# Tile 0's choices and table rows from the query units on, query weights split by ScalarE and VectorE, rows spread over the slots

## What was changed

The query units join the stream of U: ScalarE makes their high and VectorE their low parts, in a stream of 32 + 256 + 8 slots, and GpSimd stops splitting after the output projection. The loops over heads are written out. Tile 0's choices for heads 0 and 1 and its first 32 rows (3 in 2 slots, in three places) are done in the query slots from 7 and 10 on; the other 224 rows come 8 in 9 slots, the other 24 groups of choices 4 pieces in 5 slots, and the scatters 28 in 25 slots. The scale and shift of the first layer norm on the token-major copy moves from ahead of U into slots 4 to 9. The products of a query unit with the keys stand between the halves of the next unit. The weights of the first V chunk are all loaded after the first gate block.

```diff
+SLOTS = Q_HALVES + 8 * CHUNKS + 8
+FIRST_ROWS = 2 * K * HEADS
+THREE = 36
...
+GROUPS = [(0, 0), (0, 1)]
+for _n in range(24):
+    if _n in (1, 5, 9, 12, 16, 19):
+        GROUPS.append((0, sum(t == 0 for t, _ in GROUPS)))
+    elif _n >= 22:
+        GROUPS.append((1, _n - 22))
+    else:
+        _q = sum(t >= 2 for t, _ in GROUPS)
+        GROUPS.append((2 + _q % 2, _q // 2))
+SECOND_GROUPS = [m for m, (t, _) in enumerate(GROUPS) if t >= 2]
...
+def rows_by(x):
+    if x < 10:
+        return 0
+    if x < Q_HALVES:
+        return min(2 * K, 3 * (x - 9) // 2)
+    return min(FIRST_ROWS, 2 * K + 8 * (x - Q_HALVES + 1) // 9)
+def pieces_by(x):
+    first = 0 if x < 7 else min(8, 4 * (x - 6))
+    second = 0 if x < 12 else min(8, (x - 12) // 2 + 1)
+    rest = 0 if x < Q_HALVES else min(8 * 24, 4 * (x - Q_HALVES + 1) // 5)
+    return first + second + rest
...
+def place_of(r):
+    return r % 3 if r < THREE else (r - THREE - 1) % 4
...
+            def fetch_before(u):
+                for m in range(len(GROUPS)):
+                    at = 6 if m == 0 else 8 if m == 1 else -(-(piece_slot(m - 2, 0) + 2) // 2) + 3
+                    if at == u:
+                        fetch_keys(m)
+            for u in range(NW, KT + 4 * CHUNKS):
+                fetch_before(u)
+                sp.wait_ge(halves_done, H_STREAM + 2 * (u + 1 - NW))
+                sp.dma_start(wslot[u % NW], w_units[U_PQ + u] if u < KT else u_units[u - KT]
+                             ).then_inc(w_landed[u % NW], 16)
...
-            for s in range(3):
-                load_v(0, s)
...
             for n in range(2):
                 sp.wait_ge(scattered[n], 16 * K * HEADS)
             sp.wait_ge(chosen_all, 1)
             sp.wait_ge(p_stored, 16 * 2)
             load_ab(0, 0)
-            load_v(0, 3)
+            for s in range(NW):
+                load_v(0, s)
...
+            def high(n, slot, landed):
+                act.wait_ge(halves_done, H_STREAM + max(n - 3, 0) if isinstance(n, int) else H_STREAM + n - 3)
+                half = slot % 2
+                if half == 0:
+                    act.wait_ge(w_landed[slot // 2], landed)
+                act.activation(hi4[:, slot % 4, :], wslot[slot // 2][:, half * HALF:(half + 1) * HALF], ACT.Copy
+                               ).then_inc(hi_done, 1)
+            def stream_high(x):
+                high(x, x % 8, 16 * (U_PQ // NW + x // 8 + 1))
+            for x in range(4):
+                stream_high(x)
...
+            def small_work(x):
+                for g in range(HEADS):
+                    ahead = 3 if g == 0 else 1
+                    if x == row_slot(2 * K * g + K - 1) + ahead:
                         act.wait_ge(dots_done, g + 1)
                         act.activation(act_g, act_u, ACT.Gelu_apprx_tanh).then_inc(gelu_out, 1)
-                    first = isinstance(g, int) and g == 0
-                    if k % 8 == 7 and (k < 31 or first):
-                        softmax((1 if first else 3 * g + 2) + k // 8)
-                    if last and k == 26:
-                        high_ab(0, 0)
-                    if last and k == 29:
-                        high_ab(1, 1)
-            u_slots(0)
-            with act.Fori(1, HEADS - 1) as g:
-                u_slots(g)
-            u_slots(HEADS - 1, True)
+                for m in range(len(GROUPS)):
+                    if x == piece_slot(m, 4) + (4 if m == 0 else 2):
+                        softmax(m)
+            for n in range(KT):
+                stream_high(2 * n + 4)
+                if n:
+                    peer_s(n - 1, (n - 1) % 2)
+                small_work(2 * n + 4)
+                stream_high(2 * n + 5)
+                peer_q(n, n % 2)
+                small_work(2 * n + 5)
+            for x in range(Q_HALVES + 4, SLOTS):
+                stream_high(x)
+                if x == Q_HALVES + 4:
+                    peer_s(KT - 1, 1)
+                if x % 8 == 3 and x >= Q_HALVES + 11:
+                    c = (x - Q_HALVES - 11) // 8
+                    products_out(c, (c + 1) % 2)
+                small_work(x)
+                if x == SLOTS - 11:
+                    high_ab(0, 0)
+                if x == SLOTS - 3:
+                    high_ab(1, 1)
...
-            with pool.Fori(1, U_PEER // NW) as r:
+            with pool.Fori(1, U_PQ // NW) as r:
...
+            def row(r):
+                if r == THREE:
+                    for n in range(2):
+                        pool.wait_ge(key_stored[n], 16 * HEADS)
+                elif r >= 3:
+                    pool.wait_ge(row_used, r - 2 if r < THREE else r - 3)
+                n = r % (2 * K)
+                idx = st_u[:, n:n + 1] if n < K else st_v[:, n - K:n - K + 1]
+                gather(gslot[place_of(r)], peer_u if n < K else peer_v, idx, g_landed[place_of(r)])
...
+            def scatter_slot(n):
+                q = n // K
+                return max(piece_slot(SECOND_GROUPS[q], 7) + 1, Q_HALVES + 10 + 25 * n // 28)
...
+            for r in range(FIRST_ROWS):
+                if r % (2 * K) == 0:
+                    pool.wait_ge(staged_u, r // (2 * K) + 1)
+                if r == 2:
+                    pool.wait_ge(rows_free, 1)
+                if r % (2 * K) == K:
+                    pool.wait_ge(staged_v, r // (2 * K) + 1)
+                if r >= NG:
+                    stores = scatters_before(stores, row_slot(r - NG))
+                row(r)
+            pool.wait_ge(staged_u, HEADS + 1)
+            for j in range(NG):
+                late(j, j, st_u[:, j:j + 1])
+                stores = scatters_before(stores, row_slot(FIRST_ROWS + j - NG))
+            stores = scatters_before(stores, SLOTS)
...
             for k in range(KT):
+                if k % 5 == 0:
+                    low(k // 5, k // 5)
                 dve.wait_ge(h_copied, k + 1)
                 dve.tensor_copy(src_high[:, k, :], raw_h[:, k % 8, :]).then_inc(h_high, 1)
                 dve.wait_ge(h_high, k + 1)
                 dve.tensor_tensor(src_low[:, k, :], raw_h[:, k % 8, :], src_high[:, k, :].bitcast(F32),
                                   ALU.subtract).then_inc(h_split, 1)
...
+            def first_rows(x):
+                for r in range(rows_by(x - 1), rows_by(x)):
+                    g, n = r // (2 * K), r % (2 * K)
+                    if n < K:
+                        dot(r, n)
+                    if n == K - 1:
+                        dve.drain().then_inc(dots_done, 1)
+                    if n == 9:
                         dve.tensor_copy(st_v, st_u)
                         dve.drain().then_inc(staged_v, 1)
-                    if last and k == 23:
-                        dve.drain().then_inc(chosen_all, 1)
-                    if k >= K:
-                        if k == K:
-                            weigh_first(g)
-                        add_row(32 * g + k, k % NG, k - K, acc0)
-                    if last and k == 24:
-                        stage_values(0)
-                        stage_second(0, slice(0, 8))
-                        stage_second(0, slice(8, 16))
-                        dve.sem_inc(staged_u, 1)
-                    if last and k == 25:
-                        mult_ab(0, 0)
-                    if last and k == 27:
-                        low_ab(0, 0)
-                    if last and k == 28:
-                        mult_ab(1, 1)
-                    if last and k == 30:
-                        low_ab(1, 1)
-            u_slots(0)
-            with dve.Fori(1, HEADS - 1) as g:
-                u_slots(g)
-            u_slots(HEADS - 1, True)
+                    if n == K:
+                        weigh_first(g)
+                    if n >= K:
+                        add_row(r, n - K)
+            def choices(x):
+                for n in range(pieces_by(x - 1), pieces_by(x)):
+                    m, piece = n // 8, n % 8
+                    t, h = GROUPS[m]
+                    choose(m, m % 2, 16 * (m // 2 + 1), piece, t, h)
+            for x in range(4, SLOTS):
+                low(x, x % 8)
+                if x == 4:
+                    dve.wait_ge(rows_landed, 16)
+                    dve.tensor_scalar(col[:, 0:1], base[:, HEADS:HEADS + 1], 1.0 / EXPERTS, None, ALU.mult)
+                    finish_tok(0)
+                    dve.tensor_scalar(col[:, 1:2], col[:, 0:1], float(P), None, ALU.add)
+                if x in (5, 6):
+                    finish_tok(x - 4)
+                if x == 9:
+                    finish_tok(3)
+                    dve.tensor_scalar(acc0, h_tok[:, 0, :], ALPHA, None, ALU.mult)
+                    dve.drain().then_inc(rows_free, 1)
+                first_rows(x)
+                choices(x)
+                if x == piece_slot(SOFT_U - 1, 7):
+                    dve.drain().then_inc(chosen_all, 1)
+                if x == max(row_slot(FIRST_ROWS - K - 1), piece_slot(SOFT_U - 2, 7)) + 1:
+                    stage_values(0)
```

(154 more changed lines are left out.)

84 lines of the change are left out of this document (13 added, 71 removed).

## The program it belongs to

```python
def peer(x, w_pq, sub_keys, peer_u, peer_v):
    def block(xb):
        q = (xb @ w_pq).reshape(PEER_TOKEN_BLOCK, PEER_HEADS, 2, PEER_HALF)
        s1 = jnp.einsum('thd,hnd->thn', q[:, :, 0], sub_keys[:, 0])
        s2 = jnp.einsum('thd,hnd->thn', q[:, :, 1], sub_keys[:, 1])
        v1, i1 = lax.top_k(s1, K)
        v2, i2 = lax.top_k(s2, K)
        cand = (v1[..., :, None] + v2[..., None, :]).reshape(PEER_TOKEN_BLOCK, PEER_HEADS, K * K)
        vs, ci = lax.top_k(cand, K)
        e1 = jnp.take_along_axis(i1, ci // K, axis=-1)
        e2 = jnp.take_along_axis(i2, ci % K, axis=-1)
        expert = e1 * N_KEYS + e2
        gates = jax.nn.softmax(vs.astype(jnp.float32), axis=-1)
        u = peer_u[expert]
        act = jax.nn.gelu(jnp.einsum('thkd,td->thk', u, xb))
        return jnp.einsum('thk,thkd->td', gates * act, peer_v[expert])
    return lax.map(block, xt).reshape(B, S, D)
# around it: h = layer_norm(ALPHA * h + mix); h = layer_norm(ALPHA * h + peer(h))
```

## Baseline

| | us |
|---|---|
| time, median of 3 | 3186.87 (3185.84 to 3187.15) |
| profiled execution: its time | 3188.19 |
| profiled execution: its span | 3186.3 |
| TensorE matmul busy | 2834.2 (89%) |
| VectorE busy | 2239.5 (70%) |
| ScalarE busy | 850.1 (27%) |
| GpSimd busy | 1980.8 (62%) |
| low parts of U and V, 512 x 1221 ns | 621.0 |
| first slot of U; first matmul of V | at 1024; at 2303 |

### Its profile

One profiled execution on the slowest core, in us unless ns is written; L12 is line 12 of the kernel. 1 busy time (PEld: TensorE's weight loads), 2 busy tenths in 40 slices (PEclk: granted clock), 3 DMA queues, 4 the chain that ended last, 5 costly groups with the idle time before them and its releaser, 6 DMA issues.

```text
span 3186.3 us, 38915 instructions
## 1 busy us (share of the span) xinstructions
PE 2834.2 (89%) x13536; PEld 2440.2 (77%) x13536; DVE 2239.5 (70%) x2997; ACT 850.1 (27%) x997; POOL 1980.8 (62%) x1093
## 2 busy tenths in 40 slices
PE   7999989999899999989999989988387988898885
PEld 6888778788688988988888888887365766676674
DVE  5006744510701899888989898988588988898889
ACT  1004400000111333333333333332133333343332
POOL 5666645466554478888888888888654434443531
PEclk9999999999999999999999999999699999999998
DMA  5222272142233899999999999998788998898896
GB/s 206 92 94 98 95 277 79 66 185 92 73 107 102 347 352 347 350 344 349 349 354 348 357 345 356 347 356 294 267 320 345 386 346 341 340 384 340 353 378 249
DMA packets 231951, 861.30 MB, mean 270 GB/s; under 512 B 56272, under 2 KB 135248, under 8 KB 138960
## 3 DMA queue, kind: packets, MB, share of 16 engines
q0 software_dynamic: 96256, 402.90, 34.9%
q1 hardware_dynamic: 88944, 400.58, 33.9%
q10 hardware_dynamic: 46688, 57.03, 5.0%
HBM read 809.97 MB, written 50.46 MB: 270 GB/s over the span
## 4 chain that ended last, share of the span: by engine, by line
PE 27%; DVE 24%; DVEq 19%; issue 12%; DMA 7%; POOL 6%; ACTq 2%; ACT 1%; POOLq 1%; SPq 0%
DVE lo L1056 6%; PE psum L1244 5%; PE psum L1246 4%; PE psum L1245 4%; PE psum L1264 3%; PE psum L1266 3%; PE psum L1265 3%; DVE rows L1067 3%; DVE vg L1067 3%; POOL gate_d L654 2%; DVEq L1011 2%; DVEq L1021 2%; DVEq L1028 2%; DMA work<-products,work 2%; DVEq L1005 2%
## 5 line engine op out<-in xcount | busy, mean ns | idle before, releaser
L539 ACT ACTIVATE hi<-ring 128x1024 fp32r<-128x1024 f32 x512 | 535.7, 1058 | 1131.1 <-PE psum L1440 747.5
L1438 PE MATMUL psum<-src_high,hi 128*128 128x384 f32 x2048 | 710.0, 347 | 111.1 <-DVE lo L1056 108.4
L1056 DVE TENSOR_TENSOR lo<-ring,hi 128x1024 fp32r<-128x1024 f32 x512 | 621.0, 1221 | 214.8 <-ACT hi L539 188.8
L1440 PE MATMUL psum<-src_high,lo 128*128 128x384 f32 x2048 | 689.6, 337 | 0.0
L1439 PE MATMUL psum<-src_low,hi 128*128 128x384 f32 x2048 | 689.0, 336 | 0.0
L654 POOL DMA_INDIRECT gate_d<-work x256 | 596.8, 2331 | 78.0 <-issue 77.4
L1465 PE MATMUL psum<-hi,ab_high 128*128 128x512 f32 x1024 | 416.8, 407 | 156.0 <-DVE lo L1056 113.5
L1438 PEld LDWEIGHTS psum<-src_high,hi 128*128 128x128 f32 x2048 | 386.8, 189 | 172.0 <-DVE lo L1056 156.1
L625 POOL TENSOR_SCALAR w_high<-ring 128x1024 fp32r<-128x1024 f32 x160 | 180.4, 1127 | 407.0 <-PE psum L1246 249.3
L627 POOL TENSOR_TENSOR w_low<-ring,w_high 128x1024 fp32r<-128x1024 f32 x160 | 400.2, 2501 | 23.6 <-issue 0.2
L1466 PE MATMUL psum<-lo,ab_high 128*128 128x512 f32 x1024 | 406.5, 397 | 0.0
(11 more groups left out here) (225 smaller groups left out, 3950.8 us busy)
## 6 DMA issues: line engine op xcount, KB each, us to landing
ring<-u_units SPq DMA_DIRECT2D x128, 1024.0 KB, 7.4
ring<-peer_v SPq DMA_DIRECT2D x128, 1024.0 KB, 7.3
ring<-w_units SPq DMA_DIRECT2D x79, 1024.0 KB, 4.7
products<-mid ACTq DMA_DIRECT2D x32, 768.0 KB, 11.2
gate_d<-big ACTq DMA_DIRECT2D x16, 1024.0 KB, 13.4
big<-gate_d SPq DMA_DIRECT2D x24, 512.0 KB, 7.1
big<-products SPq DMA_DIRECT2D x24, 512.0 KB, 9.4
vg<-x_tok ACTq DMA_DIRECT2D x4, 1024.0 KB, 8.2
```

Source lines behind the costliest of these rows:

```text
L539: act.activation(hi4[:, slot % 4, :], wslot[slot // 2][:, half * HALF:(half + 1) * HALF], ACT.Copy).then_inc(hi_done, 1)
L1056: dve.tensor_tensor(lo4[:, slot // 2, half, :], wslot[slot // 2][:, half * HALF:(half + 1) * HALF], hi4[:, slot % 4, :].bitcast(F32), ALU. ...
L1438: pe.matmul(dst, wh, src_high[:, kt, P:SEQ], start=(kt == 0), stop=False)
L1440: mm = pe.matmul(dst, wl, src_high[:, kt, P:SEQ], start=False, stop=(kt == KT - 1))
```

## Measured

Change in run time: -3.2%.

| | before | after |
|---|---|---|
| time, median of 4 | 3187.01 (3185.84 to 3189.05) | 3085.1 (3075.61 to 3092.93) |
| profiled execution: its span | 3186.3 | 3079.9 |
| ratio after to before | | 0.968 (95% interval 0.9663 to 0.9697) |

The account below looks back on a forecast made before the run. The prediction took data movement to bound the kernel in U, with VectorE close behind. From 3187 us it took 85 for U, added 12 for the queries and took 17 at U's end: 3097 us, range 3065 to 3140.

Parts of the forecast that it names:

- The step that failed: In U, while expert weights stream, data movement binds: 1.56 MB a slot at 352 GB/s, 4.43 us.
- U, 85 us forecast: In U, a slot carries 8/9 of a row and falls from 4.76 to 4.43 us; 256 slots save 85 us.
- The queries, 12 us of loss forecast: In the queries, 22 slots with rows take 6.0 us each; with four low halves ahead, 12 us added.
- The four low halves put ahead of the queries: Ahead of the queries, four low halves (4.9 us) enter VectorE's busy stretch; counted within the 12 us added.
- The end of U, 17 us of gain forecast: At U's end, scatters finish some 20 slots early, so loads start earlier; 17 us of TensorE's 42 us wait gained.
- The strongest rival: In the queries, low halves behind late rows: 32 rows at 9 us, +175 us, kernel about 3265 us; slower 0.06.

## Review

### Why the prediction was right, and where it was not

The forecast was 3097 us with a range of 3065 to 3140; 3085.1 us was measured. The total came out by luck. U gave 26 us less than forecast and for another reason; the step from U to V gave 23 us more, the queries cost 10 us less, and V, for which nothing was counted, gave 9.5 us.

**The main cause** of the 102 us is that the change takes work off GpSimd's in-order list of indirect DMAs while U streams, and ends that list earlier. Before, GpSimd was full in U: one table row and one gate scatter a slot, 1.88 us (234.4 us for 125) and 2.33 us with 0.30 us behind each, is 4.8 us, which is the slot. 32 of 256 rows now go out in the query stage, where GpSimd no longer splits weights and has time. U got 58.7 us shorter by that and by the earlier end of the scatters, and the step from U to V 39.6 us shorter because the last scatter comes 153 us earlier. The numbers that show it: in the changed kernel, adding 32 scatters that carry next to no data and give no other engine work cost 67.5 us; leaving out 128 of 256 scatters saved 99 us; leaving out half of the weight bytes of U saved nothing (3088.9 us). No run put the 32 rows themselves back, and what the two groups of top-16 choices that left VectorE's U stage are worth was not tried apart.

**The step that failed** is "what binds the kernel in U is data movement", with its 1.56 MB a slot at 352 GB/s. A DMA share of 0.98 was read as a limit. With half of the weight bytes of U left out in the kernel before the change, a slot stayed at 4.8 us while the rate fell from 350 to 296 GB/s. The DMA engines could do more all along: they moved 373 GB/s in the queries after the change and in U with half of the scatters gone. The Trainium skill warns of this in "Perfetto Trace Analysis", section "Identifying the Most-Contended Engine", where occupancy of the 16 DMA engines is called misleading, and the section "What "DMA-bound" means" lists an issuing engine's track solid with DMA work as a bound of its own. This case's trace agrees: 0.98 busy, and not the limit, with GpSimd's track full. The window row of the kernel before already held it: GpSimd busy for 261.8 of 300 us in 126 instructions, and 0.30 us of issue behind each of 126 makes 300.

**U, 85 us forecast, 58.7 us measured.** The sum went by rows per slot alone. GpSimd's list also has the scatters, and the change packed those closer (from 1500 to 2100, 146 in 129 slots, before 125 in 125), so there a slot only fell from 4.80 to 4.64 us: 0.91 rows of 1.66 us and 1.13 scatters of 2.25 us, with 0.30 us each, is 4.67. Over the first 240 of U's 256 slots the change gave 38.5 us. The other 20.3 us lie in the last 16. There the kernel before issued nearly two scatters a slot (25 scatters and 13 rows in 15 slots) and a slot took 5.92 us; the changed kernel has no scatter left there, as the last one starts at 2126, and a slot takes 4.56 us. What was right was the sign, and that a slot pays for 8/9 of a row instead of one, but it pays in GpSimd's time.

**The queries, 12 us of loss forecast, 1.5 us measured.** The 22 slots with rows were priced at 6.0 us, for 2.1 MB at 352 GB/s, where TensorE was said to take 5.3 us. That 5.3 was too low: before the change the halves of the query weights started 5.54 and 6.25 us apart in turn, 5.9 on average. (The terms as stated, 22 times 0.7 us and 4.9 us, would make 20 us; why 12 was taken isn't said.) The rate there became 373 GB/s. The 1.5 us is a balance too. From the first to the last half of the queries TensorE did lose 8.5 us (201.1 us for 192.5), 5.7 of them in the halves that have rows. From the last half to U's first matmul it gained 6.4 us (5.5 us for 11.9), of which 4.5 were a wait for U's first low half; the forecast did not count that. The four low halves put ahead of the queries cost nothing that shows: the queries begin at 821.3 us, before at 821.9.

**The end of U, 17 us of gain forecast, 39.6 us measured.** The reasoning, that loads of the gates can start earlier when the scatters end earlier, held: the last scatter starts at 2125.8 us instead of 2278.8, and the wait of TensorE shrank from 42.2 to 2.7 us. Holding the last 16 scatters back behind tile 0's last row brought 25.9 us of waiting back, and 27 us in the median of four executions that lie up to 26 us apart. The size was cut down on the grounds that data movement binds the next stage too, so that an earlier start would be paid back there. It was not: V did not get longer, it got 9.5 us shorter. Why V is shorter wasn't tried. Before, the last 8 rows of tile 0 (2.35 us of VectorE each, 18.8 us) fell into V's first 8 slots, but only 1.7 of the 9.5 us lie there; 7.5 us lie in its slots 17 to 24, and their cause stays open.

**The strongest rival**, three places for rows in the queries and low halves stuck behind late rows, did not happen: from 840 to 1027 TensorE's matmuls waited 8.4 us for halves, where they had waited 9.1 us before (4.6 and 4.5).

### What to carry to other kernels

A DMA share near 1 need not mean that bandwidth is the limit (0.98 was not, here); look at the engine that issues them, add its fixed time behind each instruction to its busy time, and if that fills the stretch, price the change in its instructions. Bytes and instructions can be told apart by halving one and keeping the other. Where a later stage needs the last item of such a list, plan where the list ends, and not only how fast it runs.

### What the runs showed of the hardware

**GpSimd's indirect DMAs wait behind VectorE.** In the changed kernel a scatter takes 1.55 us at least and 2.3 us on average. The timeline of the kernel after, GpSimd (start us, us):

```profile
1704.64 3.04 POOL L695 DMA_INDIRECT gate_d<-work  x1 [0.30 <-issue]
...
1709.61 1.58 POOL L695 DMA_INDIRECT gate_d<-work  x1 [0.30 <-issue]
...
1720.82 3.35 POOL L695 DMA_INDIRECT gate_d<-work  x1 [0.30 <-issue]
...
1725.78 3.60 POOL L695 DMA_INDIRECT gate_d<-work  x1 [0.30 <-issue]
```

and VectorE in the same stretch:

```profile
1703.92 2.29 DVE L1094 SCALAR_TENSOR_TENSOR rows<-rows,vg 128x2048 f32<-128x2048 f32 x1 [2.32 <-DMA rows<-peer_u,work]
...
1710.07 2.29 DVE L1094 SCALAR_TENSOR_TENSOR work<-work,vg 128x2048 f32<-128x2048 f32 x1 [1.65 <-DMA work<-peer_u,work]
...
1720.42 2.29 DVE L1094 SCALAR_TENSOR_TENSOR ring<-ring,vg 128x2048 f32<-128x2048 f32 x1 [2.83 <-DMA ring<-peer_u,work]
...
1725.65 2.28 DVE L1094 SCALAR_TENSOR_TENSOR rows<-rows,vg 128x2048 f32<-128x2048 f32 x1
```

The three long scatters begin inside row arithmetic and end 1.47, 1.46 and 1.45 us after its end (7.68 to 6.21, 24.17 to 22.71, 29.38 to 27.93 past 1700). The short one, 1.58 us, began 0.46 us before VectorE's instruction did. Over the whole trace it is the same: 83 of the 256 scatters began while VectorE had no TENSOR_TENSOR or SCALAR_TENSOR_TENSOR of over 1 us under way, and took 1.55 to 1.79 us; the other 173 ended 1.45 us (median) after the VectorE instruction in which they began. So such a scatter stands still until VectorE's instruction is over, and then takes about as long as an undisturbed one. Halving the width of that arithmetic shortened the mean scatter from 2273 to 1863 ns. The Trainium skill describes an exclusive lock on ports that VectorE and GpSimd share in "SBUF — State Buffer", section "Who interferes with whom": whoever issues first holds them for the whole instruction, and VectorE takes part of them when it reads two tensors in SBUF. This case's timeline agrees with the lock where VectorE was first. It shows no wait the other way: the VectorE instruction that began inside the short scatter took its usual 2.29 us. The same section infers that a two-input VectorE instruction leaves the writing of DMA descriptors alone; here the measurements above say otherwise for indirect DMAs, which also read their indices from SBUF.

**TensorE's floor in U.** With VectorE's arithmetic on tile 0's rows done at half width, U ran at 4.16 us a slot, 1065 us, with TensorE busy without a gap. The changed kernel's 1175 us leave some 110 us above it.
